# One layer with attention and a bidirectional RWKV-7: rope's products a block sooner, and loads and masked sums in other places

### What is the reference?

```python
def rms_norm(x, g, eps=NORM_EPS):
    xf = x.astype(jnp.float32)
    y = xf * lax.rsqrt(jnp.mean(xf * xf, axis=-1, keepdims=True) + eps)
    return (y * g.astype(jnp.float32)).astype(x.dtype)

def apply_rope(x, cos, sin):
    xf = x.astype(jnp.float32).reshape(x.shape[:-1] + (HEAD_DIM // 2, 2))
    x1, x2 = xf[..., 0], xf[..., 1]
    ...
    out = jnp.stack([x1 * c - x2 * s, x1 * s + x2 * c], axis=-1)
    return out.reshape(x.shape).astype(x.dtype)

def axial_gqa_attention(q, k, v, q_gain, k_gain):
    ...
    q = rms_norm(q.reshape(b, n, ATTN_HEADS, HEAD_DIM), q_gain)
    k = rms_norm(k.reshape(b, n, ATTN_KV_HEADS, HEAD_DIM), k_gain)
    ...
    q = apply_rope(q, cos, sin)
    k = apply_rope(k, cos, sin)
    ...
        s = jnp.einsum('bqhgd,bkhd->bhgqk', qi, k, preferred_element_type=jnp.float32) * scale
        p = jax.nn.softmax(s, axis=-1).astype(v.dtype)
        return jnp.einsum('bhgqk,bkhd->bqhgd', p, v)

def rwkv7_bidirectional(z, w0, w_up, a0, a_up, g_up, k_k, k_a, r_k, lnx_w, lnx_b):
    ...
    w_log = -jax.nn.softplus(-(w0.astype(f32) + jnp.einsum('btdr,drc->btdc', jnp.tanh(wd), w_up.astype(f32)))) - 0.5
    a = jax.nn.sigmoid(a0.astype(f32) + jnp.einsum('btdr,drc->btdc', ad, a_up.astype(f32)))
    ...
    k_bonus = hs(0.5 * (k_dir[:, :, 0] + k_dir[:, :, 1]))
    bonus = jnp.sum(hs(r) * k_bonus * r_k.astype(f32), axis=-1, keepdims=True) * hs(v)
    return (y + bonus.reshape(b, n, RWKV_WIDTH)) * g

def encoder_layer(...):
    u = rms_norm(x, ln_mix_pre) @ w_in
    attn = axial_gqa_attention(...)
    rw = rwkv7_bidirectional(centred_shift_mix(u[..., OFF_R:OFF_GATE], shift_mu), ...)
    ...
```

### Which lines change?

There are four edits. In rope, the chain of the queries, the four last steps of the keys (swap, add, swap, add) and the load of the queries' tables each stand one product earlier. At the start of the second stage the constant rows are fetched from ScalarE's queue instead of behind the query heads on SyncE's, and ScalarE instead of GpSimd writes the zeros beneath the low parts, some steps later; GpSimd's two transfers of `valid` then have nothing ahead of them. At the start of the third stage the preparation's loads stand ahead of the level tables, and among them `up_own` first. In the preparation the masked sums (`sumrb`, `bonus`) stand two places later.

```diff
@@ -594,7 +594,7 @@
     units = lambda names: [names] * PAIRS
     dve_prep = Steps(sem("dve_prep"), units(
         ["kkraw", "cum", "mid", "end", "centre", "before", "kfac", "clamp", "invert", "spread", "kk", "kb", "rb", "kka",
-         "xr", "xa", "bonus", "xb", "xk"]))
+         "xr", "xa", "xb", "xk", "bonus"]))
     act_prep = Steps(sem("act_prep"), units(["sig", "square", "al", "norm", "g", "er", "vt", "ea", "eb"]))
     pool_prep = Steps(sem("pool_prep"), units(["kdir"]))
     pe_prep = Steps(sem("pe_prep"), units(["xw", "xa", "sumsq", "xg", "turnn", "turnv", "sumrb"]))
@@ -610,8 +610,8 @@
             sp.dma_start(tile, uT[block][:, PRE:N]).then_inc(loaded, 16)
 
     def sync_start(sp):
+        sp.dma_start(up_s, at["up_own"][0]).then_inc(up_in, 16)
         load(sp, 0)
-        sp.dma_start(up_s, at["up_own"][0]).then_inc(up_in, 16)
 
     def sync_place(sp, u, place):
         if place == 9 and u + 1 < PAIRS:
@@ -748,16 +748,16 @@
             done(dve.scalar_tensor_tensor(out=out("a"), in0=twice(kk_s), scalar=-1.0, in1=each(ea_s),
                                           op0=ALU.mult, op1=ALU.mult), "xa")
         if place == 11:
-            pe_did("sumrb")
-            dve.wait_ge(v_in, loaded)
-            done(dve.tensor_tensor(bonus_s[:, p, :], PR[1], v_s, ALU.mult), "bonus")
-        if place == 12:
             act_did("eb")
             mine("kka")
             done(dve.scalar_tensor_tensor(out=out("b"), in0=each(al_s), scalar=0.5, in1=each(eb_s),
                                           op0=ALU.mult, op1=ALU.mult), "xb")
+        if place == 12:
+            done(dve.tensor_tensor(out("k"), each(kd_s), each(eb_s), ALU.mult), "xk")
         if place == 13:
-            done(dve.tensor_tensor(out("k"), each(kd_s), each(eb_s), ALU.mult), "xk")
+            pe_did("sumrb")
+            dve.wait_ge(v_in, loaded)
+            done(dve.tensor_tensor(bonus_s[:, p, :], PR[1], v_s, ALU.mult), "bonus")
         if place == 14:
 
             dve.wait_ge(exps_done, 2 * u + 2)
@@ -805,7 +805,7 @@
             for t in halves:
                 mm = pe.transpose(PR[0][:, t], v_s[:, t], id_s[:, :])
             done(mm, "turnv")
-        if place == 10:
+        if place == 12:
             dve_did("rb")
             act_did("vt")
             done(pe.matmul(PR[1], hs_s[:, :], sq_s, start=True, stop=True), "sumrb")
@@ -1007,12 +1007,12 @@
         START, BESIDE = products_to(B_RV[0]) + NB, 9
         AFTER = (0, 2, 2, 4, 5, 6, 7, 7, 8, 8, 8, 8, 8, 8)
 
-        K_AT, Q_AT, Q_OUT = products_to(B_K) + 1, products_to(B_K) + 15, START + 3 * BESIDE + 1
-        ROPE = {products_to(B_RV[0]): [("load", 0)], K_AT + 16: [("load", 1)]}
+        K_AT, Q_AT, Q_OUT = products_to(B_K) + 1, products_to(B_K) + 14, START + 3 * BESIDE + 1
+        ROPE = {products_to(B_RV[0]): [("load", 0)], K_AT + 15: [("load", 1)]}
         CHAIN = {0: ("square",), 2: ("sum",), 3: ("root",), 4: ("spread",), 6: ("turn", 0), 7: ("scale", 0), 8: ("turn", 1),
                  9: ("scale", 1), 10: ("rotate",)}
         LAST = {0: ("swap", 0), 1: ("add", 0), 2: ("swap", 1), 3: ("add", 1)}
-        for u, (n0, n1) in enumerate(((K_AT, K_AT + 12), (Q_AT, Q_OUT))):
+        for u, (n0, n1) in enumerate(((K_AT, K_AT + 11), (Q_AT, Q_OUT))):
             for n, steps in ((n0, CHAIN), (n1, LAST)):
                 for after, (what, *g) in steps.items():
                     ROPE.setdefault(n + after, []).append((what, u, *g))
@@ -1328,8 +1328,7 @@
                     if u:
                         sp.dma_start(kx[u][0:HD, :], k_att[HD:P, :]).then_inc(heads_in[u], 16)
                     else:
-                        for tile, rows in ((qu_s, "q_rows"), (ku_s, "k_rows")):
-                            sp.dma_start(tile[HD:P, :], at[rows]).then_inc(rows_in, 16)
+                        sp.wait_ge(rows_in, 32)
                 for i in range(2):
                     sp.wait_ge(const.u_stored[i], stored_by(max(b for b in STORED if b % 2 == i)))
                 sp.dma_start(gd_s, uT[B_GD][:, PRE:N]).then_inc(lora_in, 16)
@@ -1346,10 +1345,6 @@
             @block.gpsimd
             def _(pool):
 
-                pool.wait_ge(rows_in, 32)
-                for tile, rows in ((q_lo, qu_s), (k_lo, ku_s)):
-                    pool.tensor_scalar(tile[HD:P, :], rows[HD:P, :], 0.0, None, ALU.mult).then_inc(low_rows_set, 1)
-                pool.wait_ge(low_rows_set, 2)
                 for u in U2:
                     pool.dma_start(va[u][:, :, HD:P], at["valid"].rearrange("p (t n) -> p t n", t=NT)).then_inc(va_set, 16)
 
@@ -1357,6 +1352,9 @@
 
             @block.scalar
             def _(act):
+                for tile, rows in ((qu_s, "q_rows"), (ku_s, "k_rows")):
+                    act.dma_start(tile[HD:P, :], at[rows]).then_inc(rows_in, 16)
+
                 def attend(what, u, *i):
                     if what == "high" and u == 0:
                         act.activation(k_hi[0][0:HD, :], kx[0][0:HD, :], ACT.Copy).then_inc(hi_ready, 1)
@@ -1364,10 +1362,12 @@
                         act.activation(q_hi[0][0:HD, :], qx[0][0:HD, :], ACT.Copy).then_inc(hi_ready, 1)
                     if what == "high" and u == 1:
 
+                        act.wait_ge(rows_in, 32)
+                        for tile, rows in ((q_lo, qu_s), (k_lo, ku_s)):
+                            act.activation(tile[HD:P, :], rows[HD:P, :], ACT.Copy, scale=0.0).then_inc(low_rows_set, 1)
                         act.wait_ge(heads_in[1], 48)
                         for tile, lora in ((wd_own, wd_s), (ad_own, ad_s)):
                             act.activation(tile, lora[:, PRE:N], ACT.Copy).then_inc(lora_kept, 1)
-                        act.wait_ge(rows_in, 32)
                         act.wait_ge(lora_kept, 2)
                         for tile, x in ((k_hi[1], ku_s), (q_hi[1], qu_s)):
                             act.activation(tile, x, ACT.Copy).then_inc(hi_ready, 1)
@@ -1902,6 +1902,7 @@
 
                 @block.sync
                 def _(sp):
+                    prep.sync_start(sp)
                     for d in D2:
                         for q in map(half, R2):
                             sp.dma_start(level_s[q, d, :, :], at["levels"][d, 0:END, q, q].rearrange("l p n -> p l n"))\
@@ -1919,7 +1920,6 @@
                             for j in range(RING):
                                 en.load(sp, j, KD, w_s, at["w_rest"])
 
-                    prep.sync_start(sp)
                     def level(m, n, part):
                         if (n, part) == PARTS[4] and m + 1 < NM:
                             send_solution(sp, m + 1, len(STEPS) - 1)
```

### What did one profiled run look like?

The page is one execution under the profiler, slowest core; times in us unless marked ns, Lnnn a source line. Parts: engine busy times, 40 slices in busy tenths (PEclk is TensorE's granted clock), DMA queues, the critical chain, the costliest instruction groups (busy, mean ns, idle before and its releaser), DMA issues. The chain is left out here.

```text
span 936.6 us, 19617 instructions; the slowest of 8 cores (927.1 to 936.6 us)
## 1 busy us (share of the span) xinstructions
PE 840.6 (90%) x8006; PEld 765.8 (82%) x8006; DVE 550.8 (59%) x1087; ACT 392.2 (42%) x752; POOL 192.8 (21%) x399
## 2 busy tenths in 40 slices
PE   5899999898568997898999999999997999999995
PEld 4899988797526545787888888899997999999994
DVE  6833487476565404767854543448685866666444
ACT  5421444433314133556633323537454644444440
POOL 4411123031230241444245544000000200000001
PEclk9999999898859997899999999999999799999997
DMA  6514333233240102222121112324555355555551
GB/s 162 146 43 148 109 109 123 91 132 89 67 106 1 38 19 55 62 61 53 33 56 33 33 32 62 112 91 152 164 165 174 114 180 178 181 182 170 187 163 45
DMA packets 58541, 96.38 MB, mean 103 GB/s; under 512 B 27570, under 2 KB 34450, under 8 KB 58324
## 3 DMA queue, kind: packets, MB, share of 16 engines
q1 hardware_dynamic: 58068, 94.07, 33.0%
q0 software_dynamic: 384, 1.07, 0.5%
HBM read 81.86 MB, written 12.47 MB: 101 GB/s over the span
## 5 line engine op out<-in xcount | busy, mean ns | idle before, releaser
L87 PE MATMUL pr_u_ps<-pr_h_hi,pr_whi 128*128 128x258 f32 x456 | 135.0, 296 | 8.2 <-DVE pr_wlo L1148 6.3
L87 PE MATMUL fi_b<-en_h_hi,en_whi 128*128 128x256 f32 x448 | 131.7, 294 | 6.4 <-DVE en_h_lo L2551 5.4
L197 DVE TENSOR_TENSOR en_wlo<-spare,en_whi 128x1024 fp32r<-128x1024 f32 (+1 forms) x100 | 119.3, 1198 | 18.8 <-ACT en_whi L192 14.3
L87 PE MATMUL fi_b<-en_h_hi,en_wlo 128*128 128x256 f32 x448 | 130.0, 290 | 0.0
L87 PE MATMUL fi_b<-en_h_lo,en_whi 128*128 128x256 f32 x448 | 130.0, 290 | 0.0
L87 PE MATMUL pr_u_ps<-pr_h_lo,pr_whi 128*128 128x258 f32 x456 | 129.9, 285 | 0.0
L87 PE MATMUL pr_u_ps<-pr_h_hi,pr_wlo 128*128 128x258 f32 x456 | 129.8, 285 | 0.0
L192 ACT ACTIVATE en_whi<-spare 128x1024 fp32r<-128x1024 f32 (+1 forms) x100 | 102.8, 1031 | 21.6 <-PE fi_b L87 21.5
L87 PEld LDWEIGHTS pr_u_ps<-pr_h_hi,pr_whi 128*128 128x128 f32 x456 | 87.6, 192 | 11.3 <-DVE pr_wlo L1148 5.4
L87 PEld LDWEIGHTS fi_b<-en_h_hi,en_whi 128*128 128x128 f32 x448 | 89.9, 201 | 7.6 <-issue 6.9
L87 PEld LDWEIGHTS fi_b<-en_h_hi,en_wlo 128*128 128x128 f32 x448 | 90.2, 201 | 0.0
(11 more groups left out here) (349 smaller groups left out, 1932.1 us busy)
## 6 DMA issues: line engine op xcount, KB each, us to landing
spare<-w_rest SPq DMA_DIRECT2D x92, 512.0 KB, 3.8
pr_w<-w_in SPq DMA_DIRECT2D x21, 512.0 KB, 5.4
uT<-branches SPq DMA_DIRECT2D x9, 512.0 KB, 3.1
pp_work<-xT SPq DMA_DIRECT2D x16, 258.0 KB, 4.2
blocks_a<-rf_abk SPq DMA_DIRECT2D x12, 256.0 KB, 2.2
spare<-w_rest SPq DMA_DIRECT2D x8, 384.0 KB, 4.0
blocks_a<-rw_abk SPq DMA_DIRECT2D x8, 256.0 KB, 2.4
rf_abk<-uT SPq DMA_DIRECT2D x13, 128.0 KB, 2.5
```

The source lines that it names most:

```text
L87: mm = pe.matmul(out, w[a](k), x[b](k), start=start and k == 0 and part == 0, stop=stop and k == kt - 1 and part == 2)
L197: dve.tensor_tensor(self.w_lo[j % RING][:, 0:kt, :], w_s[j % RING][:, 0:kt * P].rearrange("p (k n) -> p k n", k=kt), self.w_hi[j % RING][: ...
```

### What were the times without the change?

| | |
|---|---|
| time, median of 3 runs | 932.68 us (932.64 to 936.41) |
| the profiled execution's own time | 938.96 us |
| its span, slowest core (5) | 936.6 us; the other cores 927.1 to 936.1 |
| TensorE (PE) busy | 840.6 us, 90% of the span |
| VectorE (DVE), ScalarE (ACT), GpSimd (POOL) busy | 550.8, 392.2, 192.8 us |
| granted clock of core 5, 100 to 250 us / 245 to 262 / 262 to 284 | 0.95 / 0.69 / 0.50 |
| granted clock of core 5, 350 to 370 us / 370 to 440 | 0.74 / 0.95 |
| issue and time to landing of `q_rows` | 255.12 us, 4.2 us later |
| issue and time to landing of `k_rows` | 255.75 us, 4.9 us later |
| issue of the three loads k, v, r, and of `up_own` (third stage) | 354.31 and 356.99 us |

### Did it help?

The edit saved 0.69% of the run time.

The changed kernel takes 927.45 us (median of 20 runs), the one before 933.27 us (median of 20 runs taken beside it). The ratio is 0.9931, with a 95% interval of 0.9911 to 0.9952: a small gain, 5.8 us by the medians, clear of the noise and near the 926.3 us that were forecast. In some executions the cores of one or both dies were granted a clearly lower clock; the medians of times count these, the ratios and the means of the cores' spans do not.

The account below looks back on a forecast made before the run. TensorE, busy 90% of the span, was taken as the bound, so changes in its waits count: 2.3 + 4.2 + 0.4 = 6.9 us off 932.7, some perhaps lost downstream, giving 926.3 us, range 922.5 to 931.0.

Parts of the forecast that it names:

- The order of the loads: Third stage's start: TensorE's 4.4 us wait for up_own goes, level tables about 3 us later but in time; 4.2 us gained.
- The start of the second stage: Second stage's start: k_rows about 1.5 us sooner, VectorE's second copy 0.8 us shorter, ScalarE's query copy hidden; 2.3 us gained.
- Rope: Rope's products: waits of 3.1 and 1.3 us go, a new one of 4.0 us comes; net 0.4 us gained.
- The three waits that I read: Rope: sum's wait for the keys' last add (3.1 us), queries' swap wait (1.3 us), keys' first swap's new wait (4.0 us).
- The masked sums: Preparation: the sums' new place, two places later, was worth nothing that could be priced.
- the way to slower: New rope wait stays, both old ones stay, tables and crowded transfers eat both starts' gains: about 937 us; chance of slower 0.04.
- the new rope wait: Rope: keys' first swap, now ahead of the product-sum, waits for a rotation ending at 147.03; 4.0 us.
- the two starts: Starts of the second and third stages, forecast to gain 2.3 and 4.2 us.

### Why was the prediction right, and where not?

The forecast was 926.3 us and the kernel took 927.45. The total came out because errors of several microseconds cancel, which is luck. The main cause of the gain is the order of loads at the third stage's start: with that edit alone the cores' mean span fell by 3.8 us of the 6.4 us that the whole change took off. Rope alone gave 1.9, the constant rows alone 1.0, and the masked sums alone cost 2.3. These sum to 4.4 us, with an error of about 1 us, so 2 us are missing to 6.4. By the stages' lengths they lie in the third stage: there the loads alone gave 3.0 us and the sums alone cost 2.4, against the kernels with neither, yet the whole change shortened it by 2.5. About 1 us of that is less time at the lower clock (9.4 us in that stage, 11.3 by adding up the single edits); the rest stays open.

- **The order of the loads, forecast 4.2 us, measured 3.8.** The step was that the wait of 4.4 us for the preparation's weights goes, that the level tables land later but in time, and that all of it reaches the end. The wait went. The tables landed later by what was forecast, but not in time: TensorE now waits about 1 us each for VectorE's masking and for the product behind it. The stretch up to the solver's first masked product still shortened by 5.7 us, more than the wait, because TensorE ran it at the full clock (time at the lower clock 0.4 instead of 6.7 us), and 2.3 us were lost again behind it, where the time at the lower clock is 4.1 us longer (worth 2.1 us) and one of the two new waits stands. The clock, which the forecast left out, gave on one side and took on the other, and so the term came out.
- **The start of the second stage, forecast 2.3 us, measured none at the start and 1.0 in all.** This step failed. I priced when the constant rows land and let ScalarE's copy of the query heads stay hidden. But that copy waits for the heads, and these now share the DMA engines with 0.5 MB of rows on ScalarE's queue and 0.5 MB that GpSimd sends at once. With the constant rows' edit alone the second of the heads' two transfers took 7.1 us from issue to landing instead of 2.4, and TensorE's first score came 9.0 us after the stage's start, against 9.1 (6.8 and 8.7 us in the whole change). Holding GpSimd's transfers back as well brought the heads to 5.5 us and the score to 7.4, so of the 4.7 us of delay GpSimd's transfers make 1.6 and the rows 3.1. The Trainium skill, page DMA: Bandwidth & Descriptors, section "Issuing engines are not separate DMA queues", says that transfers from different engines "ultimately run on the same 16 DMA engines and interleave with each other"; by that rule the second queue saves only issue time, and the heads' longer way here agrees. VectorE's second copy did get shorter without GpSimd beside it (0.69 instead of 1.53 us), but it is no longer what the score waits for. What gain there is comes behind the score: VectorE's first maximum follows it after 1.5 us instead of 2.2, and TensorE waits 0.7 us less for the maxima.
- **Rope, forecast 0.4 us, measured 2.9 us of waits and about 2 us of time.** The three waits that I read came to 0.3 us less: the new one 3.9 us (4.0 forecast), the sum's 3.1 gone but for 0.2, the swap's 1.3 gone. What I left out are two other waits of the same stage that shrank with this edit: TensorE's for ScalarE at a unit's start from 2.9 to 1.2 us, and for the weights' low part from 2.9 to 1.4 us; a third grew by 0.8. Why these two shrank was not followed further. Whether the clock adds anything isn't shown.
- **The masked sums, forecast nothing, measured a cost of about 1.5 us.** I gave them no price since the trace shows a wait of only 0.9 us there. The wait went, but the sum's matmul now stands between two groups of 64x64 matmuls and takes 1.06 us of the queue instead of 0.53. Three of the four sums stand within the prefix's recurrence and made it 1.5 us longer, in the changed kernel and, with this edit alone, on the six cores whose clock stayed full there (as a mean of all eight 140.1 instead of 138.1 us, 0.5 us of it from two cores at the lower clock). The timed ratio of that edit alone, 1.0021, does not exclude zero; the stretch's length does. The Trainium skill, page TensorEngine Tiling (Array Packing), section "Key Properties", states that changing the tiling mode drains TensorE; the trace agrees, at 0.5 us for each such place.

Of the way to slower, the new rope wait did stay, but the rest of it did not happen: both of rope's old waits went, and the two starts together kept 4.8 us.

### What carries over to other kernels?

Price a moved transfer by what it does to those it now runs beside: name each transfer that the stage's first product waits for, and move out of the way whatever is not among them. When a step in a fixed queue moves, add up all of that engine's waits in the stage and not the two or three by the step's own name. Ask what stands on either side of a small matmul's new place: here a sum of 128 rows set between groups of 64x64 matmuls cost 0.5 us at each of three places, to save one wait of 0.8 us. And look at each core: a stretch at the lower clock on two cores of eight looked like 0.5 us of the edit's cost.

### What did the runs show of the hardware?

- The masked sum's 128x256 matmul between two groups of 64x64 matmuls took 1.06 us of TensorE's queue, and 0.53 us beside 128-row matmuls.
- After a wait of 3.9 us at 142.6 us (core 5, after) the granted clock was 0.55 and 0.50 in the next two stretches of 5 us, where the same stretches had 1.00 before; at 151 us the 128x258 matmuls then started every 0.22 us instead of every 0.12.

```profile
145.00:150.00 5.00, 3.49 (x11) 2.48 (x11) 3.05 (x8) 0.00 (x0) 0.00 (x0) 0.55 0.28 81
150.00:155.00 5.00, 5.00 (x24) 5.00 (x24) 0.96 (x3) 1.13 (x2) 0.00 (x0) 0.50 0.00 0
```

- After waits of 1.3 and 2.9 us close together it fell too (0.72 and 0.60, 215 to 225 us of core 5 before), and after a single one of 2.7 us at 182 us it did not. Waits don't tell all of it: on core 5 after the change it fell to 0.86 between 170 and 180 us with no wait over 0.5 us in the 20 us before.
- The heads' two transfers of 128 KB landed 2.5 and 2.4 us after issue with only their own queue at work, in 4.8 and 7.1 us beside 1 MB from two other queues, and in 4.7 and 5.5 us beside 0.5 MB from one.
